# Two layer decoder trunk on eight cores: index, gate and attention tables built on chip, and a new order of the retrieval's start

## What was changed

Two parts. First, three tables leave the transferred constants: the causal mask of the attention (256 columns), the bias of the gMLP (256) and the selection of the stacks (192), together 704 of 1,284 columns, with one column of token numbers added. The selection is copied on GpSimd from the identity. A small transfer of 2 rows of 640 columns goes out on ScalarE's queue; two products with 256 columns each spread its rows over 128 partitions, behind the transposes of the latents; ScalarE copies the result to SBUF, and GpSimd makes the mask from it. Second, the order at the start of a retrieval: ScalarE places the indices of step 0 (layer 0) ahead of the copy of the first stack, where they stood behind it; the exponentials come behind the third block's scores and the gates behind all blocks; VectorE finds the scores of the picks behind all subtractions, where they stood among them; TensorE moves the gates of step 0 behind the last block's scores.

```diff
-CONSTS = [("conv_cols", 5 * KC), ("lat_gain", QCH + KVCH), ("col_gain", 2), ("gm_bias", 4 * SLOT),
+CONSTS = [("conv_cols", 5 * KC), ("lat_gain", QCH + KVCH), ("col_gain", 2), ("both", 1),
           ("halo", 1), ("set_mask", 2 * SETS), ("group_sel", 2 * GROUPS), ("tok_mask", 4 + 4), ("v_gain", 4),
-          ("rope_gain", 2 * ROPE), ("ident3", STACK), ("stack_sel", 2 * PARTS * STACK), ("causal", SEQ), ("gm_causal", NBLK * SLOT), ("taps", KC * TAPS)]
+          ("rope_gain", 2 * ROPE), ("ident3", STACK), ("gm_causal", NBLK * SLOT), ("taps", KC * TAPS)]
...
+        core_rows = sb("core_rows", [2, SEQ + 4 * SLOT + P])
+        spread = sb("spread", [P, SEQ + 4 * SLOT])
+        stack_sel = sb("stack_sel", [P, 2, PARTS * STACK])
...
+        causal, gm_bias = spread[:, 0:SEQ], shaped(spread[:, SEQ:SEQ + 4 * SLOT], (4, SLOT))
...
@@ gpsimd
             pool.wait_ge(S("c_ident"), 1)
+            pool.tensor_copy(stack_sel[:, :, :].rearrange("p i (m k) -> p i m k", k=STACK),
+                             ident[:, 0:2 * STACK].rearrange("p (i k) -> p i k", k=STACK).unsqueeze(2).broadcast_to([P, 2, PARTS, STACK]))
...
             pool.wait_ge(S("in_const"), 16)
+            pool.wait_ge(S("rows_kept"), 1)
+            pool.tensor_scalar(causal, causal, const("both"), NEG, ALU.is_gt, ALU.mult).then_inc(S("masked"), 1)
...
@@ def pe_peer(pe, layer):
             for b in range(2, nblocks):
                 multiply(pe, name, b, h_win, range(KC))
                 turn(pe, name, b)
                 scores(b)
-                if b == 2:
-                    gate_by_expert(0)
+            gate_by_expert(0)
...
@@ tensor, behind the transposes of the latents
+            pe.wait_ge(S("in_rows"), 16)
+            pe.matmul(bank[1][:, 0:SEQ], ones[0:2, :], core_rows[:, 0:SEQ], start=True, stop=True)
+            pe.matmul(bank[1][:, SEQ:SEQ + 4 * SLOT], core_rows[:, SEQ + 4 * SLOT:], core_rows[:, SEQ:SEQ + 4 * SLOT],
+                      start=True, stop=True).then_inc(S("rows_spread"), 1)
 
             pe.wait_ge(S("lat_q_n"), 1)
...
             pe.wait_ge(S("lat_kv_n"), 1)
+            pe.wait_ge(S("rows_kept"), 1)
...
@@ def act_peer(act, layer): split(i, n)
                     act.activation(rest[layer][i][:, :], wide[i][0:rows, :], ACT.Copy, scale=stack_r[0:rows, i:i + 1])
+                    if layer == 0 and i == 0:
+                        indices(0)
                     act.activation(stack[i][:, :], wide[i][0:rows, :], ACT.Copy, scale=stack_r[0:rows, i:i + 1]).then_inc(S("part0"), 1)
...
             else:
                 block_staged(1)
                 split(0, 0)
-                indices(0)
                 split(1, 0)
-            exps(0)
             for n in range(1, PARTS):
                 for i in range(2 - layer):
                     split(i, n)
             for b in range(2, nblocks):
                 block_staged(b)
                 if b == 2:
-                    gates(0)
+                    exps(0)
+            gates(0)
...
@@ scalar
             act.dma_start(gains[:, :], t["gains"]).then_inc(S("in_gains"), 16)
+            act.dma_start(core_rows[:, :], t["rows"]).then_inc(S("in_rows"), 16)
...
             a.then_inc(S("lat_q_n"), 1)
+            act.wait_ge(S("rows_spread"), 1)
+            act.activation(spread[:, :], bank[1][:, :], ACT.Copy).then_inc(S("rows_kept"), 1)
...
@@ vector, def peer(layer, x)
                         dve.tensor_tensor(rest[layer][i][0:rows, :], rest[layer][i][0:rows, :], stack[i][0:rows, :], ALU.subtract).then_inc(S(f"rest{n}"), 1)
-                        if n == 0 and i == 0:
-                            picks_found(layer)
-                            scores_placed(layer)
-                    if n == 0:
-                        gates_shifted(layer)
-                        if layer:
-
-                            first_eight(layer, 1)
-                            next_eight(layer, 1)
-                gates_spread(layer, 0)
+                picks_found(layer)
+                scores_placed(layer)
+                gates_shifted(layer)
+                if layer:
+
+                    first_eight(layer, 1)
+                    next_eight(layer, 1)
                 if layer:
                     candidates(layer, 1)
                     best_of_candidates(layer)
                     picks_sorted(layer)
+                gates_spread(layer, 0)
+                if layer:
                     rows_spread(layer, 1)
                     picks_found(layer)
...
+            dve.wait_ge(S("masked"), 1)
             for pair in range(2):
...
-                                                 scalar=q_scale[:, h:h + 1], in1=const("causal"), op0=ALU.mult, op1=ALU.add)
+                                                 scalar=q_scale[:, h:h + 1], in1=causal, op0=ALU.mult, op1=ALU.add)
```

More of the change, by code:

```diff
@@ L234, in build @@
         v_gain = const("v_gain")
-        gm_bias = shaped(const("gm_bias"), (4, SLOT))
+        causal, gm_bias = spread[:, 0:SEQ], shaped(spread[:, SEQ:SEQ + 4 * SLOT], (4, SLOT))
         set_mask = shaped(const("set_mask"), (2, SETS))
@@ L239, in build @@
         rope_gain = shaped(const("rope_gain"), (2, ROPE))
-        stack_sel = shaped(const("stack_sel"), (2, PARTS * STACK))
         gm_causal = shaped(const("gm_causal"), (NBLK, SLOT))
@@ L460, in _ @@
                 f = pool.memset(freq[:, k:k + 1], float(np.float32(THETA) ** (-np.float32(k) / np.float32(HALF))))
-            f.then_inc(S("c_freq"), 1)
+            f.then_inc(S("c_ident"), 1)
             for k in range(KC):
@@ L508, in _ @@
                             pool.tensor_scalar(idx_parts[:, layer, 0:1], idx[:, sg, q:q + 1], 2, None, ALU.mult)
-                            pool.tensor_scalar(idx_parts[:, layer, 1:2], idx[:, sg, q:q + 1], 2, 1, ALU.mult, ALU.add).then_inc(S("idx_parted"), 1)
-                            pool.wait_ge(S("idx_parted"), layer + 1)
+                            pool.tensor_scalar(idx_parts[:, layer, 1:2], idx[:, sg, q:q + 1], 2, 1, ALU.mult, ALU.add).then_inc(S("pool_step"), 1)
+                            pool.wait_ge(S("pool_step"), layer + 2)
                             for half, landed in enumerate((S(f"uv_landed{n % UV}"), S("v_landed"))):
@@ L1483, in angles_begun @@
                 dve.wait_ge(S("in_pos"), 16)
-                dve.wait_ge(S("c_freq"), 1)
+                dve.wait_ge(S("c_ident"), 3)
                 chain(dve.tensor_copy(stat[:, 15, 0:3], pos_i[:, :]))
@@ L1760 @@
         c["col_gain"] = col_gain
-        bias = gm_b[:, tok % P].reshape(4, 2, 1, SLOT)
-        c["gm_bias"] = _np.broadcast_to(bias, (4, 2, GD, SLOT)).transpose(1, 2, 0, 3).reshape(P, 4 * SLOT)
         gate_slot = _np.concatenate([_np.ones(SLOT, bool), real, _np.ones(SLOT - WIN, bool)])
@@ L1780 @@
         c["ident3"] = (part[:, None] % STACK == _np.arange(STACK)).astype(f32)
-        copies = _np.arange(PARTS * STACK) % STACK
-        c["stack_sel"] = (part[:, None] == _np.concatenate([copies, copies + STACK])).astype(f32)
         both = _np.concatenate([tok, tok])
-        c["causal"] = _np.where(both[:, None] >= order[None, :], 0.0, NEG)
+        c["both"] = both[:, None]
+        bias = gm_b[:, tok % P].reshape(4, 2, SLOT).transpose(1, 0, 2).reshape(2, 4 * SLOT)
+        rows = _np.concatenate([_np.stack([order, 0 * order]), bias, part[None, :] // GD == _np.arange(2)[:, None]], axis=1).astype(f32)
         first_, last_ = order[0:P], _np.tile(order[P:P + EXTRA], EXTRAS)
@@ L1798 @@
         x_lat = _np.concatenate([x[order].T.reshape(KC, P, SEQ), a["w_in"][0, :, 2 * GH * GD:].reshape(KC, P, LAT)], axis=2)
-        own = {"gains": gains, "consts": consts, "gm_w": w, "pos": pos, "x_lat": x_lat}
+        own = {"gains": gains, "consts": consts, "gm_w": w, "pos": pos, "x_lat": x_lat, "rows": rows}
         ins.append({**shared, **{k: _np.ascontiguousarray(v) for k, v in own.items()}})
```

## The computation

```python
# layer 0: gMLP heads and latent attention in parallel, then PEER; layer 1: convolution module, then PEER
def retrieve(xb):                                   # PEER, for each token and each of 8 heads
    q = (xb @ w_q).reshape(T, PEER_HEADS, 2, PEER_HALF)
    s = jnp.einsum('thcd,chnd->thcn', q, sub_keys)
    top_s, top_i = lax.top_k(s, PEER_TOPK)          # 16 of 128 keys in each of the two halves
    cand_s = top_s[..., 0, :, None] + top_s[..., 1, None, :]
    cand_i = top_i[..., 0, :, None] * PEER_N_KEYS + top_i[..., 1, None, :]
    best_s, best_pos = lax.top_k(cand_s.reshape(T, PEER_HEADS, -1), PEER_TOPK)
    idx = jnp.take_along_axis(cand_i.reshape(T, PEER_HEADS, -1), best_pos, axis=-1)
    gate = jax.nn.softmax(best_s, axis=-1)
    act = jax.nn.gelu(jnp.einsum('thkd,td->thk', expert_u[idx], xb))
    return jnp.einsum('thk,thkd->td', gate * act, expert_v[idx])

# attention of layer 0: s = jnp.where(causal, s, -1e30)
# gMLP of layer 0: mixed = jnp.einsum('hts,bcshd->bcthd', w, vc) + b_s.T[None, None, :, :, None]
```

## The kernel as it stood

| | before |
|---|---|
| median of 3 runs | 452.36 us (451.88 to 453.46) |
| profiled execution | 452.28 us |
| its span on the slowest core | 450.2 us (cores 444.6 to 450.2) |
| TensorE busy / VectorE / ScalarE / GpSimd | 324.2 / 259.2 / 141.5 / 118.9 us |
| moved by DMA | 145.97 MB, mean 324 GB/s |
| granted TensorE clock, mean of the core | 0.700 |

### Profiler output for the unedited kernel

One profiled execution on the slowest core, in us unless ns is written; L12 is line 12 of the kernel. 1 busy time (PEld: TensorE's weight loads), 2 busy tenths in 40 slices (PEclk: granted clock), 3 DMA queues, 4 the chain that ended last, 5 costly groups with the idle time before them and its releaser, 6 DMA issues.

```text
span 450.2 us, 6264 instructions; the slowest of 8 cores (444.6 to 450.2 us)
## 1 busy us (share of the span) xinstructions
PE 324.2 (72%) x2301; PEld 126.7 (28%) x2301; DVE 259.2 (58%) x652; ACT 141.5 (31%) x394; POOL 118.9 (26%) x158
## 2 busy tenths in 40 slices
PE   6899898657568658766666668599866565958465
PEld 4433545433111112110111112387544311112100
DVE  1645633843967884469443443449289477886343
ACT  2353633652142142112311112345444124242111
POOL 2100000341425323323232340019007032324300
PEclk9999999888958655555555556889965565556755
DMA  7999999899999999999999999999999999999993
GB/s 211 305 344 338 345 325 328 298 288 324 320 344 339 340 343 338 341 329 339 321 333 333 343 333 346 336 336 329 320 310 341 341 337 343 336 340 335 328 337 150
DMA packets 22525, 145.97 MB, mean 324 GB/s; under 512 B 2656, under 2 KB 2784, under 8 KB 6496
## 3 DMA queue, kind: packets, MB, share of 16 engines
q0 software_dynamic: 14000, 99.62, 65.6%
q1 hardware_dynamic: 8352, 45.95, 30.7%
q10 hardware_dynamic: 144, 0.02, 0.0%
HBM read 145.44 MB, written 0.13 MB: 323 GB/s over the span
## 4 chain that ended last, share of the span: by engine, by line
DMA 42%; PE 30%; DVE 17%; ACT 7%; issue 3%; SPq 1%; DVEq 0%; POOL 0%; ACTq 0%
DMA sb_arena<-uv,sb_idx 27%; PE wide L574 9%; DMA sb_ring<-w_q 7%; DVE sb_junk L1400 6%; PE bank L705 5%; DMA sb_arena<-uv,sb_idx_parts 4%; PE wide L686 3%; DMA sb_ring<-x_lat 3%; DVE sb_scratch L1368 2%; PE bank L799 2%; DVE sb_scratch L1363 2%; DVE sb_scratch L1357 1%; DVE sb_arena L1440 1%; ACT sb_wv L1113 1%; PE wide L601 1%
## 5 line engine op out<-in xcount | busy, mean ns | idle before, releaser
L1400 DVE SCALAR_TENSOR_TENSOR sb_junk<-wide,sb_arena 128x1024 bf16<-128x1024 f32 x94 | 115.0, 1223 | 111.0 <-DMA sb_arena<-uv,sb_idx 72.1
L705 PE MATMUL bank<-sb_arena,sb_wv 128*32 128x256 f32 x752 | 92.5, 581 | 84.9 <-ACT sb_wv L1113 84.7
L515 POOL DMA_INDIRECT sb_arena<-uv,sb_idx x92 | 90.7, 986 | 237.6 <-PE bank L705 156.8
L686 PE MATMUL wide<-sb_stack,sb_sel 96*128 96x512 bf16 x188 | 87.7, 567 | 0.0
L1106 ACT ACTIVATE sb_acts<-sb_dots 128x1 f32<-128x1 f32 x94 | 19.0, 202 | 174.2 <-DVE sb_junk L1400 174.1
L705 PEld LDWEIGHTS bank<-sb_arena,sb_wv 128*32 128x32 f32 x752 | 18.1, 133 | 158.9 <-ACT sb_wv L1113 158.1
L574 PE MATMUL wide<-sb_ring,sb_h_win 128*32 128x128 f32 (+2 forms) x640 | 50.5, 365 | 12.7 <-DMA sb_ring<-w_q 5.7
L574 PEld LDWEIGHTS wide<-sb_ring,sb_h_win 128*64 128x64 f32 (+1 forms) x640 | 36.6, 155 | 22.7 <-DMA sb_ring<-w_q 6.6
L686 PEld LDWEIGHTS wide<-sb_stack,sb_sel 96*128 96x128 bf16 x188 | 12.9, 111 | 61.7 <-issue 58.4
L1113 ACT ACTIVATE sb_wv<-sb_gate_w,sb_acts 128x4 f32<-128x4 f32 x94 | 27.9, 297 | 3.1
L396 POOL TENSOR_TENSOR sb_arena<-sb_arena,sb_consts 128x992 f32<-128x992 f32 x4 | 8.6, 2162 | 33.3 <-DVEq L1680 33.3
(11 more groups left out here) (268 smaller groups left out, 363.7 us busy)
## 6 DMA issues: line engine op xcount, KB each, us to landing
sb_ring<-w_q SPq DMA_DIRECT2D x16, 1024.0 KB, 24.8
sb_ring<-pw SPq DMA_DIRECT2D x11, 1024.0 KB, 18.1
sb_ring<-w_in_gm SPq DMA_DIRECT2D x8, 512.0 KB, 17.4
sb_ring<-w_out SPq DMA_DIRECT2D x4, 1024.0 KB, 24.8
sb_ring<-x_lat SPq DMA_DIRECT2D x8, 464.0 KB, 9.5
sb_arena<-uv,sb_idx POOLq DMA_INDIRECT x92, 19.2
sb_ring<-mla_w_uq SPq DMA_DIRECT2D x3, 384.0 KB, 18.2
sb_ring<-mla_w_ukv SPq DMA_DIRECT2D x2, 512.0 KB, 20.2
```

What stands on the lines that cost most here:

```text
L515: pool.indirect_dma_start(uv[n % UV][:, :], None, t[f"uv{layer}"], bass.IndirectOffsetOnAxis(ap=idx[:, sg, q:q + 1], axis=0)).then_inc(S(f ...
L686: a = pe.matmul(wide[n % 2][:, cols], sel[:, col * P:(col + 1) * P], stack[which][:, cols], start=True, stop=True)
L705: a = pe.matmul(bank[half][tile * GROUP:(tile + 1) * GROUP, 0:width], wv[:, n % WV, at:at + GROUP], uv[n % UV][:, D + width * tile:D + wid ...
L1400: dve.scalar_tensor_tensor(out=junk[:, :], in0=wide[n % 2][:, :], scalar=1.0, in1=uv[n % UV][:, 0:D], op0=ALU.mult, op1=ALU.mult, accum_ou ...
```

## On the chip

About level: a run takes 0.41% less time than it did.

The changed kernel takes 450.79 us (median of 22 runs), the kernel before, run beside it, 452.71 us (22 runs). The ratio is 0.9959, interval 0.9943 to 0.9976: 0.41% or 1.9 us less. Two runs of the changed kernel (462.6 and 464.0 us) were in a slower state, in which cores of one die show a lower clock, and all ratios here leave such runs out. The profiled execution took 451.86 us, its slowest core a span of 449.7 us, the eight cores 446.7 us on average after 447.5.

A forecast was written before the change was run, and what follows sets the result against it. The kernel was taken as bound by what the DMA engines move. Only the sooner first gather counted, 0.8 us less, all other terms zero, giving 451.4 us, range 449.2 to 453.2.

The forecast's parts named there:

- the hole at 86 to 92 us: Start of layer 0's retrieval: DMA share falls in 88 to 92 us, some 2.2 us lost, until the first gather.
- The indices' step: Layer 0's retrieval: indices placed ahead of ScalarE's 1.1 us stack copy, first gather about 0.8 us sooner, 0.8 us less.
- Behind a busy DMA that gives nothing.: Layer 0's retrieval: dot products begin about 4 us sooner, but the DMA is busy, so zero gain.
- The bytes: Constants' transfer: 704 columns less, 0.36 MB or about 1.1 us, fall before the hole and only widen it: zero.
- The products: Front, on TensorE: two products spreading the tables' rows, 0.5 us, fit into its 0.81 us wait: zero.
- The late gates: GpSimd's wait for gates ends some 4 us later, gathers 6 and 7 leave later, six gathers still under way: zero.
- the rival: Late gates empty the gather queue in one layer, 2 to 3 us of DMA lost each time, 454.5 us; slower: 0.15.

## Looking back

### Why the prediction was right in its direction and short in its size

**The main cause.** The kernel is faster because in layer 0 the gathers, which fill the DMA engines, begin sooner and then do not run out. With the new order in layer 0 alone the kernel takes 0.9933 of the time before (0.9909 to 0.9957, 3.0 us less), with it in layer 1 alone 1.0001, with the tables alone 1.0012. The DMA time lost around the first gather, at 80 to 92 us, fell from 1.87 to 0.20 us with layer 0's order alone. The sooner gather does not bring this by itself. With only the indices placed sooner, 1.56 us were lost at 110 to 120 us instead, where before lost 0.13, and the ratio was 0.9998 (0.9966 to 1.0031). The steps that bring the dot products sooner close this second hole (0.04 us lost).

**The forecast.** It was 451.4 us, from a sum of 0.8 us less. Measured were 450.79 us, 1.9 us less than the kernel before beside it. The range, 449.2 to 453.2 us, held that, but it would have held no change as well. A gain of over 0.3% had been given 0.36, less than the 0.49 on a change within 0.3%. The direction came from the right mechanism; the two steps below were short.

**What bounds it.** The prediction said that the DMA engines bound the kernel and that the hole at 86 to 92 us ends with the first gather. That held: in the profile of before, the core with TensorE's product of the indices at 82.69 us, and so the first gather at 84.51 us, lost 0.84 us, the one with the gather at 86.90 us lost 3.48.

**The indices' step.** The prediction gave 0.8 us to the earlier placing of the indices. The placing is worth 0.9 us: 1.82 us from TensorE's product of the indices to the first gather before, 0.93 after. But the prediction missed the larger part beside it. The gather instruction on GpSimd took 3.11 us before on every core, while VectorE ran a subtraction and a comparison with two SBUF inputs each, back to back. In the new order it starts ahead of them and takes 1.08 us, so it ends 2.0 us sooner besides. With the gather left where it was and only the comparison moved away, it took 1.77 us, so what VectorE runs beside it is what lengthens it. The 3.11 us stood in the trace of before, where the prediction took them as the price of a gather; its neighbours, at 0.94 to 1.09 us, said otherwise. This is the term that was sized too small. On the same front (a line through the eight cores, with TensorE's product of the indices at 84.2 us) the hole is an estimated 2.0 us smaller with only the indices placed sooner, not 0.8.

The Trainium skill, "SBUF — State Buffer", section "SBUF: two separate sides", says that VectorE and GpSimd share a pair of SBUF ports as an exclusive lock: whichever starts first holds it for its whole instruction, and among VectorE's operations those with two SBUF inputs take it, against a GpSimd operation that reads SBUF. The trace agrees for a gather that comes second: one that met one such operation ended 0.8 to 0.9 us behind its end, the one that met two ended 0.9 us behind the second's, about what a gather alone takes (0.94 us). For a gather that comes first the trace shows no block: with the new order in both layers a subtraction started at 85.04 us, before the first gather's end at 85.33, and took its usual 1.22 us. That the ports are the cause is not shown by a run.

**"Behind a busy DMA that gives nothing."** This step failed. The prediction saw that the dot products would start 4 us sooner and counted zero, since the engines were full. They started 5.8 us sooner behind TensorE's product of the indices (18.6 us on average after 24.4). The engines were full because eight gathers and some slabs were under way, and the ninth gather needs the first buffer back. Eight gathers last about 25 us (an estimate, 1.05 MB each at 338 GB/s). Before, 23.6 us passed from the end of the first gather instruction to the start of the ninth, just short of running dry. With the first gather sooner and the dots not, it was 27.1 us, and the engines ran empty. With both it is 20.2 to 20.8 us. The sooner dots are what lets the sooner gather count.

**The bytes.** Zero was predicted for 0.36 MB less ahead of the hole, and the tables alone, at 1.0012 (0.9987 to 1.0037), bear it out: the hole grew by 1.9 us, 1.1 us of it on the same front, which is the time of the bytes. In the profiled execution of the changed kernel the hole is still 1.81 us, but its front was 2.2 us late; on the same front it is an estimated 0.4 us, and 0.6 us with the order alone, so no cost of the tables is seen there.

**The products.** 0.5 us was estimated for the two products that spread the tables' rows, from products on 64 columns of weights side by side. They took 1.1 us, more than the 0.81 us wait that was to hide them, and w_uq's product comes 0.2 us later. The effect on the time is below what the runs resolve.

**The late gates.** In layer 0 they cost nothing, as predicted: the seventh gather comes 17.9 us behind the first instead of 15.2, with 0.23 us lost in 92 to 110 us after 0.16. The wait for them ended 2 us later behind TensorE's product of the indices, not 4. In layer 1 the engines do run short, 1.03 us lost in 360 to 380 us after 0.20, which the prediction had only as the rival. The order in layer 1 alone still has the time of before: 0.7 us more are lost there, and 1.1 us less behind 420 us.

**What stays open.** With layer 0's order alone the kernel came out at 0.9933, with both layers' at 0.9972 and a spread that overlaps, so whether the layer 1 half costs anything on top is not known. Nor is the share of the sooner dots by themselves. Picks and gates later in both layers, without the indices ahead, measured 0.9994 (0.9972 to 1.0016), while the mean over the cores fell by 1.0 us, with a first gather instruction shorter by 1.3 us. That part was not run in layer 0 alone.

### What to carry to other kernels

In a kernel bound by DMA ask of each byte or microsecond saved whether it lies before or behind the point where the queue runs dry; 0.36 MB less ahead of it brought nothing. A sooner first transfer counts only if the buffers also come back sooner, so compare the time from the issue of the first transfer to the first reuse with what the buffers hold (here 23.6 us before and 27.1 us with only the indices placed sooner, with 25 us). And look at the duration of the instruction that issues the transfer: one that takes 3.11 us beside others at 0.94 us is waiting for something. When two single profiles are compared at one place, compare first when each arrived there: the changed kernel's first hole looked unchanged (1.81 us after 1.87) because this one execution came to it 2.2 us late.

### What was not expected of the hardware

GpSimd's gather instruction stretches by what VectorE does beside it: 0.94 us alone, 1.48 us when it starts 0.7 us ahead of the end of a two-input VectorE operation, 2.8 to 3.1 us across a subtraction and the comparison that follows it without a pause. The stretch is the same to 0.04 us on all eight cores. With only the indices placed sooner the first gather took 1.04 us and the second, which then met the same pair of operations, 2.8 us. Two operations without a pause do not always hold it through both: a gather that met a subtraction with another right behind it took 1.72 us, and one that met a comparison with a product 0.04 us behind it took 2.19 us, each ending 0.8 us behind the first of the two. What makes the difference was not tried.
